# Two edits in a single-core block kernel: the order of work ahead of the first product, and a short product ahead of 31 gate units

## The chip, the core and the metric

The kernel runs on one NeuronCore of a Trainium2 chip. TensorE (PE) multiplies, VectorE (DVE) and ScalarE (ACT) do the elementwise work and read the accumulators in PSUM, GpSimd (POOL) does small work and some loads, SyncE (SP) issues nearly all DMAs. The engines run independent instruction streams and wait for each other on semaphores. The metric is device microseconds for one execution; the profile is of one other execution of the same kernel.

## What is computed

Two transformer blocks, one after the other, on `x` of 256 rows by 1024 columns, in float32. The first block has an RG-LRU recurrent mixer, a SwiGLU feed-forward part (width 2816), a sparse attention with three branches, and a second SwiGLU part. The second block has two kinds of attention, a gated merge, and a squared-ReLU feed-forward part (width 4096). Cut to what the change touches:

```python
def rmsnorm(x, g):
    y = xf * lax.rsqrt(jnp.mean(xf * xf, axis=-1, keepdims=True) + EPS)
    return (y * g).astype(x.dtype)

hn = rmsnorm(h, norm_g[0, 0])
u = hn @ w_in                       # first product of the kernel
...
u = h @ w_gu; g, v = u[..., :D_FF], u[..., D_FF:]
return (jax.nn.silu(g) * v) @ w_down          # SwiGLU, twice
...
h = jnp.square(jax.nn.relu(x @ w_ff1)); ff = h @ w_ff2   # second block
```

## The kernel before

Every large product is made of three products of halves. A float32 matrix is split into a high part, rounded to the float32r format that TensorE multiplies at full rate, and a low part, the rest; the sum is high·high + high·low + low·high (`three`, L621). The activations stay on chip, turned so that the contraction lies on partitions: `xth` and `xtl` (high, low), 8 chunks of 128 partitions by 256 rows. `hth` and `htl` are the same for the hidden layer of a feed-forward part.

**Weights are streamed in units** of 128 by 2048 floats (1 MB). SP loads unit u into `raw[u % 4]`; ACT rounds it into `whi[u % 3]`; DVE subtracts and writes `wlo[u % 3]`; TensorE waits for `low_done` (`take`, L615) and uses both. Each unit's DMA waits until DVE is done with the unit four places before. The order of the units is written out in a list; each engine's program then walks through the same list, so the order of instructions on an engine is the order of the code.

**The head.** SP loads `x` in two tiles of 128 rows and then the first four units; ACT's queue loads the constants `cst` (identity, masks, tables) and the vectors `vec`. ACT squares tile 0 in two halves (`square`, the sums go to `stat`), POOL raises the mean to the power -1/2 (`root`, L540), DVE and ACT each scale one half of the tile into `zn` (`first_norm`, L1375 on ACT and L1931 on DVE); the same follows for tile 1. POOL's program is `root(0)`, then the rounding of the first unit (L555, the one unit that POOL rounds), then `root(1)` (L556). TensorE turns 16 blocks of `zn` by products with the identity (`to_T`, L721; these are the products of L613), ACT and DVE write `xth` and `xtl` from PSUM (`evac_T`), and then the first unit is multiplied: 32 products with its high part, chunk by chunk as `xth` and `xtl` come, and 16 with its low part, as soon as DVE has made that. DVE casts the two masks and the identity to bf16 (L2040 to L2042) ahead of everything else.

**The feed-forward parts** (`ffn`, L742, twice; `ffn_relu`, L787, once). A block b of 256 hidden columns takes three units in `ffn`: gate and up, each 48 products with 128 stationary weights and 256 moving columns (`project_T`, L627), and down, 24 products with 512 moving columns (`accumulate`, L641). On TensorE the three follow each other: gate, up, then the down product of the block before, then the next gate. `ffn_relu` has one such 48-product unit and one accumulation per block. In `ffn` block 1 has two other things between: ahead of its gate unit a product of a matrix of ones (`rep`), ahead of its up unit four transposes. From b = 2 on the gate unit stands directly behind an accumulation. In `ffn_relu` that is so from b = 3 on.

The functions that the diff touches and what calls them:

Of the kernel before, what the change touches and what calls it, by code (L numbers as in the profile page):

```python
# [123 lines left out]
def build(nc, a, out):  # L124
    with ExitStack() as top:
# [3 lines left out]
        def semaphore(name):  # L129
            return top.enter_context(nc.semaphore(name))  # L130
# [9 lines left out]
        s_b2 = semaphore("second_inputs_landed")  # L140
        s_ln1 = semaphore("ln1_landed")
        s_ln2 = semaphore("ln2_landed")
        s_out = semaphore("out_stored")
# [361 lines left out]
        def sync_program(sp):  # L505
            for t in range(NT):
                sp.dma_start(xres[:, t, :], a["x"][0, P * t:P * (t + 1), :]).then_inc(s_x[t], 16)
            zeroed = 0
            for u, (kind, src) in enumerate(units):
# [8 lines left out]
                elif kind == "pair":  # L518
                    for dst, piece in pair_pieces(src, raw[slot]):
                        sp.dma_start(dst, piece).then_inc(raw_landed[slot], 16)  # L520
                else:
                    p_, k_, n_ = src.shape
                    dst = raw[slot][0:p_, 0:k_ * n_].rearrange("p (k n) -> p k n", n=n_)
                    sp.dma_start(dst, src).then_inc(raw_landed[slot], 16)
            for t in range(NT):
# [7 lines left out]
        def gpsimd_program(pool):  # L533
# [16 lines left out]
            pool.memset(ones[:, :], 1.0).then_inc(sig["half_set"], 1)  # L550
            root(0)

            pool.wait_ge(sig["zn_dve"], 1)
            pool.wait_ge(raw_landed[0], raw_at[0])
            pool.tensor_copy(whi[0][:, :], raw[0][:, :]).then_inc(sig["rounded_first"], 1)  # L555
            root(1)  # L556
            pool.memset(xb[:, :, 0:CONV - 1], 0.0).then_inc(sig["zero_pad"], 1)
# [41 lines left out]
            for i, nm in enumerate(("ln1_g_2", "ln1_b_2")):  # L599
                pool.dma_start(bc[:, i, :], a[nm][0:1, :].to_broadcast([P, D])).then_inc(s_ln1, 16)  # L600
            root_ln(0)
            pool.wait_ge(sig["x3_done"], 4)
            for i, nm in enumerate(("ln2_g_2", "ln2_b_2")):
                pool.dma_start(bc[:, i, :], a[nm][0:1, :].to_broadcast([P, D])).then_inc(s_ln2, 16)
            root_ln(1)


        def tensor_program(pe):
# [18 lines left out]
            def project_T(hi, lo, bank, srch, srcl, nk=KD, wcols=256, chunks=(0, 1), offs=(0, S), xt=None):  # L627
# [3 lines left out]
                for j, off in zip(chunks, offs):  # L631
# [6 lines left out]
                    xt = None  # L638
                return m

            def accumulate(i, hi, lo, lh, ll, c0, first, last, aside=None):  # L641
# [100 lines left out]
            def ffn(f, n, j, acc, turn_next):  # L742
# [17 lines left out]
                for b in range(1, nb + 1):  # L760
                    if b < nb:
                        hi, lo = take(("gu", f, b, 0))
                        if b >= 3:
                            pe.wait_ge(sig["gate_scaled"], 10 * f + b - 2)
                        elif b == 2:
                            pe.wait_ge(sig["h_made"], m0 + 2)
                        project_T(hi, lo, GATE_BANK[b % 2], xth, xtl).then_inc(sig["unit_used"], 1)
                        if b == 1:
# [18 lines left out]
            def ffn_relu(n):  # L787
# [32 lines left out]
                for b in range(2, nb):  # L820
                    hi, lo = take(("gate", 2, b))
                    pe.wait_ge(sig["act_gate"], 24 + b - 1)
                    project_T(hi, lo, 4 + 2 * (b % 2), xth, xtl).then_inc(sig["unit_used"], 1)
                    if b == 2:
# [10 lines left out]
            pe.wait_ge(sig["xt_lo"], 2)  # L835
            pe.wait_ge(sig["rounded_first"], 1)
            first_hi, first_lo = (x[0][:, :].rearrange("p (k n) -> p k n", n=256) for x in (whi, wlo))
            first_out = [banks[FIRST_BANK[j]][:, 0:S] for j in range(2)]
            for k in range(KD):
                for x, signal in ((xth, "xt_hi"), (xtl, "xt_lo")):  # L840
                    pe.wait_ge(sig[signal], k + 1)
# [509 lines left out]
        def scalar_program(act):  # L1351
# [23 lines left out]
            def first_norm():  # L1375

                for t in range(NT):
                    for n in range(2):
                        act.wait_ge(s_x[t], 16)
                        square(t, n)  # L1380
                    act.wait_ge(sig["rstd_done"], t + 1)
                    act.wait_ge(sig["squared"], 2 * t + 2)
# [88 lines left out]

            act.dma_start(cst[:, 0:NCST], a["constants"]).then_inc(s_cst, 16)
            act.dma_start(vec[:, :], a["vectors"]).then_inc(s_vec, 16)
# [424 lines left out]
        def vector_program(dve):  # L1898
# [12 lines left out]
            def split_ahead(key, beyond=2):  # L1911

                while split_next[0] <= min(U[key] + beyond, NU - 1):
# [3 lines left out]
                    r, h, l = raw[u % N_RAW][0:np_], hi_of(u)[0:np_], lo_of(u)[0:np_]  # L1917
                    dve.wait_ge(*((sig["rounded"], u) if u else (sig["rounded_first"], 1)))
                    tt(l[:, 0:n], r[:, 0:n], h[:, 0:n].bitcast(F32), ALU.subtract).then_inc(sig["low_done"], 1)
# [117 lines left out]


            dve.wait_ge(s_cst, 16)
            dve.tensor_copy(causal_b[:, :], c_("causal", P))  # L2040
            dve.tensor_copy(chunk_b[:, :], c_("chunk", P))
            dve.tensor_copy(ident_b[:, :], c_("ident", P)).then_inc(sig["consts_cast"], 1)  # L2042
            first_norm()
            evac_T(0, xth, xtl, "g00")
# [659 lines left out]
            def tile_norm(t, ln, acc, landed, between=None):  # L2704
# [11 lines left out]
                if t == 0:  # L2716
                    dve.wait_ge(landed, 32)
                ks = []
# [15 lines left out]

            tile_norm(0, 0, 4, s_ln1)
            tile_norm(1, 0, 4, s_ln1, lambda: x3_low(0))
            x3_low(1)
            ffn_relu(FF2)
            for t in range(NT):
                tile_norm(t, 1, 5, s_ln2)  # L2740

# [66 lines left out]
```

## Time and profile before

| | us |
|---|---|
| median of 3 timed runs | 1108.16 (1106.07 to 1110.04) |
| the profiled execution | 1109.04 |
| span of its records on the core | 1107.2 |
| TensorE busy in the span | 1073.6 (97%) |
| VectorE, ScalarE, GpSimd busy | 713.7, 563.6, 32.7 |

The span runs from the first to the last instruction of the program; 1.84 us of the execution lie around it. All times in the views below count from the span's start. TensorE's products overlap each other in the records, since they are pipelined: what a product costs is the distance from its start to the start of the next, not its duration. The views read are the page (busy shares, chain), the timeline of single instructions, sums over windows, and the DMA issues.

### The profile page before, as it was taken

What the parts mean: (1) busy time and instruction counts of PE and PEld (TensorE: products, weight loads), DVE (VectorE), ACT (ScalarE), POOL (GpSimd) and SP (SyncE); (2) the same over time, 40 slices, a digit from 0 to 9 for tenths busy, and PEclk for the clock granted to TensorE, in tenths of its full rate; (3) what the DMA queues carried; (4) which work ended last, traced back from release to release, by engine and by line L of the source; (5) the groups of instructions that cost most, each with busy time, mean ns of one, the idle gap of its engine ahead of it and who ended that gap; (6) DMA issues with size and microseconds to landing.
All of it is one profiled execution on the core that took longest, in us unless ns stands there. A gap on an engine that the chain in (4) does not pass through costs nothing.

```text
span 1107.2 us, 17256 instructions
## 1 busy us (share of the span) xinstructions
PE 1073.6 (97%) x7210; PEld 977.6 (88%) x7210; DVE 713.7 (64%) x937; ACT 563.6 (51%) x798; POOL 32.7 (3%) x46
## 2 busy tenths in 40 slices
PE   5999999999999999998999999999999998999997
PEld 5998889999988998776899999997789988999996
DVE  5878865555568866764575554575657686555556
ACT  5899664443456554653553454454456444444441
POOL 1100010000000000000100000000000100000000
PEclk9999999999999999999999999999999998999999
DMA  6645656556545873002575555555343563655531
GB/s 210 208 142 201 210 157 232 189 172 203 183 132 151 235 234 127 1 1 72 149 266 188 190 191 190 191 178 165 118 147 117 188 222 113 212 197 180 198 138 38
DMA packets 127868, 183.61 MB, mean 166 GB/s; under 512 B 7040, under 2 KB 103488, under 8 KB 127664
## 3 DMA queue, kind: packets, MB, share of 16 engines
q1 hardware_dynamic: 126272, 178.08, 49.1%
q0 software_dynamic: 1232, 4.08, 1.4%
q8 instruction: 57, 0.93, 0.3%
q10 hardware_dynamic: 288, 0.36, 0.1%
q14 instruction: 19, 0.16, 0.0%
HBM read 181.45 MB, written 1.05 MB: 165 GB/s over the span
## 4 chain that ended last, share of the span: by engine, by line
PE 86%; DVE 7%; ACT 4%; issue 1%; DMA 1%; POOL 0%; SPq 0%; DVEq 0%; ACTq 0%; POOLq 0%
PE bank L610 83%; PE bank L613 4%; DVE wlo L1903 2%; ACT whi L1369 1%; ACT L1356 1%; DVE xres L1909 1%; DMA raw<-in_a_w_in 1%; DVE xc L1909 1%; ACT work L1356 1%; DVE bn L2711 0%; DVE rr L2101 0%; ACT rr L1356 0%; DVE xtl L1903 0%; DVE ii L1903 0%; ACT ii L1356 0%
## 5 line engine op out<-in xcount | busy, mean ns | idle before, releaser
L1903 DVE TENSOR_TENSOR wlo<-raw,whi 128x2048 fp32r<-128x2048 f32 (+2 forms) x173 | 389.2, 2255 | 213.6 <-ACT whi L1369 213.4
L1369 ACT CAST whi<-raw 128x2048 fp32r<-128x2048 f32 (+4 forms) x172 | 322.4, 1880 | 170.3 <-PE bank L610 170.2
L610 PE MATMUL bank<-xth,whi 128*128 128x256 f32 x1280 | 359.9, 282 | 2.4 <-DVE wlo L1903 0.9
L610 PE MATMUL bank<-xtl,whi 128*128 128x256 f32 x1280 | 357.2, 280 | 0.0
L610 PE MATMUL bank<-xth,wlo 128*128 128x256 f32 x1280 | 355.3, 279 | 0.0
L610 PEld LDWEIGHTS bank<-xth,whi 128*128 128x128 f32 x1280 | 240.7, 189 | 5.9 <-issue 2.7
L610 PEld LDWEIGHTS bank<-xth,wlo 128*128 128x128 f32 x1280 | 242.7, 190 | 0.0
L610 PEld LDWEIGHTS bank<-xtl,whi 128*128 128x128 f32 x1280 | 240.7, 189 | 1.3
L610 PE MATMUL bank<-whi,xth 128*128 128x512 f32 (+2 forms) x208 | 81.2, 400 | 4.5 <-DVE xtl L1903 4.5
L610 PE MATMUL bank<-wlo,xth 128*128 128x512 f32 (+2 forms) x208 | 78.4, 386 | 0.0
L1356 ACT ACTIVATE pb<-bank,nm 128x128 f32<-128x128 f32 (+1 forms) x96 | 39.7, 419 | 71.0 <-DVE nm L2600 31.6
L610 PE MATMUL bank<-whi,hth 128*128 128x512 f32 (+1 forms) x192 | 60.2, 381 | 0.0
L610 PE MATMUL bank<-whi,htl 128*128 128x512 f32 (+1 forms) x192 | 60.0, 380 | 0.0
L610 PE MATMUL bank<-wlo,hth 128*128 128x512 f32 (+1 forms) x192 | 60.0, 380 | 0.0
L610 PE MATMUL bank<-whi,xtl 128*128 128x512 f32 (+2 forms) x208 | 59.2, 388 | 0.0
L1356 ACT ACTIVATE work<-work 128x512 f32<-128x512 f32 (+1 forms) x21 | 13.3, 632 | 83.7 <-DVE work L1903 83.7
L610 PEld LDWEIGHTS bank<-whi,xth 128*128 128x128 f32 x208 | 40.6, 196 | 14.2 <-issue 6.9
L610 PE MATMUL bank<-whi,mh 128*128 128x512 f32 x160 | 52.0, 390 | 0.0
L610 PE MATMUL bank<-wlo,mh 128*128 128x512 f32 x160 | 51.9, 389 | 0.0
L610 PE MATMUL bank<-whi,ml 128*128 128x512 f32 x160 | 51.8, 389 | 0.0
L610 PEld LDWEIGHTS bank<-wlo,xth 128*128 128x128 f32 x208 | 40.7, 196 | 6.5
L610 PEld LDWEIGHTS bank<-whi,xtl 128*128 128x128 f32 x208 | 40.0, 195 | 7.0
(277 smaller groups left out, 1449.1 us busy)
## 6 DMA issues: line engine op xcount, KB each, us to landing
raw<-in_ffn_w_gu SPq DMA_DIRECT2D x40, 1024.0 KB, 5.1
raw<-in_w_ff SPq DMA_DIRECT2D x32, 1024.0 KB, 5.3
raw<-in_ffn_w_down SPq DMA_DIRECT2D x22, 1024.0 KB, 5.0
raw<-in_w_in SPq DMA_DIRECT2D x20, 1024.0 KB, 5.1
raw<-in_a_w_in SPq DMA_DIRECT2D x12, 1024.0 KB, 6.3
raw<-in_b_w_q SPq DMA_DIRECT2D x8, 792.0 KB, 5.1
raw<-in_a_w_out SPq DMA_DIRECT2D x6, 1024.0 KB, 4.9
raw<-in_kv_w SPq DMA_DIRECT2D x6, 1024.0 KB, 5.2
```

Of the source, the lines that this page charges most:

```text
L610: return pe.matmul(out_, lhs, rhs, start=start, stop=stop, skip_group_check=True)
L613: return pe.transpose(out_, x, ident[0:n, 0:n])
L1356: return act.activation(out_, x, func, bias=bias, scale=scale, accum_out=accum)
L1369: act.copy(hi_of(u)[0:np_, 0:n], raw[u % N_RAW][0:np_, 0:n]).then_inc(sig["rounded"], 1)
L1903: return dve.tensor_tensor(out_, x, y, op)
L1909: return dve.scalar_tensor_tensor(out_, x, s, y, op0, op1)
```

## The change

Two things that have nothing to do with each other.

**In the head.** ACT squares both tiles before it scales either. On POOL both `root` calls stand ahead of the rounding of the first unit; that rounding waits for both of DVE's scalings (`zn_dve` 2, before 1) and is made in two halves of 1024 columns. SP loads the first unit in two halves on two semaphores, and TensorE waits for each half where it needs it (chunks 0 and 4) and no longer for the whole ahead of chunk 0. The constants go from ACT's queue to SP's, behind `x`. DVE's three casts come behind its scalings. Two semaphores for the layer norm rows late in the kernel become one, which frees the one that the second half needs.

POOL's program in the head before (`rstd` is the root, `whi` the first unit, `xb` a buffer's padding):

```order
L550 MEMSET ones 128x128
L540 ISA
L540 TENSOR_TENSOR rstd<-stat,half 128x1
L555 CAST whi<-raw 128x2048
L540 TENSOR_TENSOR rstd<-stat,half 128x1
L557 MEMSET xb 128x12x3
```

And now:

```order
L555 MEMSET ones 128x128
L545 ISA
L545 TENSOR_TENSOR rstd<-stat,half 128x1 x2
L561 CAST whi<-raw 128x1024
L563 CAST whi<-raw 128x1024
L564 MEMSET xb 128x12x3
```

The second root stands ahead of the rounding, which is now two instructions of half the size. ACT's program before, from its first DMA to the first write of `xth`:

```order
L1472 DMA cst<-in_constants 128x548
L1473 DMA vec<-in_vectors 128x160
L1356 ACT_TABLE_LOAD
L1356 ACTIVATE work,stat<-xres 128x512 x2
L1356 ACTIVATE work<-xres,rstd 128x512
L1356 ACTIVATE work,stat<-xres 128x512 x2
L1356 ACTIVATE work<-xres,rstd 128x512
```

And now (`work,stat` is a squaring, `work<-xres,rstd` a scaling):

```order
L1489 DMA vec<-in_vectors 128x160
L1372 ACT_TABLE_LOAD
L1372 ACTIVATE work,stat<-xres 128x512 x4
L1372 ACTIVATE work<-xres,rstd 128x512 x2
```

The four squarings stand together ahead of the two scalings, and one DMA is gone.

**In the feed-forward parts.** A product of the bf16 identity with 32 of its own columns is put ahead of the gate unit, into the first 32 columns of the bank that this unit then overwrites; nobody reads it. It stands in both `ffn` for b = 2 to 10 (18 products) and in `ffn_relu` for b = 3 to 15 (13 products), 31 in all. TensorE's program in the first `ffn` before, at the end of an accumulation and the start of the next gate unit:

```order
L610 MATMUL bank<-whi,hth 128x512 x2
L610 MATMUL bank<-wlo,hth 128x512 x2
L610 MATMUL bank<-whi,htl 128x512 x2
L610 MATMUL bank<-xth,whi 128x256
L610 MATMUL bank<-xtl,whi 128x256
L610 MATMUL bank<-xth,wlo 128x256
```

And now:

```order
L617 MATMUL bank<-whi,hth 128x512 x2
L617 MATMUL bank<-wlo,hth 128x512 x2
L617 MATMUL bank<-whi,htl 128x512 x2
L617 MATMUL bank<-ident_b 128x32
L617 MATMUL bank<-xth,whi 128x256
L617 MATMUL bank<-xtl,whi 128x256
L617 MATMUL bank<-xth,wlo 128x256
```

One row is new; nothing else moves there. The diff, without the semaphore's renaming late in the kernel:

```diff
 # SP
             for t in range(NT):
                 sp.dma_start(xres[:, t, :], a["x"][0, P * t:P * (t + 1), :]).then_inc(s_x[t], 16)
+            sp.dma_start(cst[:, 0:NCST], a["constants"]).then_inc(s_cst, 16)
...
-                    sp.dma_start(dst, src).then_inc(raw_landed[slot], 16)
+                    if u == 0:
+                        sp.dma_start(dst[:, 0:4, :], src[:, 0:4, :]).then_inc(raw_landed[0], 16)
+                        sp.dma_start(dst[:, 4:8, :], src[:, 4:8, :]).then_inc(s_raw0b, 16)
+                    else:
+                        sp.dma_start(dst, src).then_inc(raw_landed[slot], 16)
...
 # POOL
             root(0)
-
-            pool.wait_ge(sig["zn_dve"], 1)
+            root(1)
+
+            pool.wait_ge(sig["zn_dve"], 2)
             pool.wait_ge(raw_landed[0], raw_at[0])
-            pool.tensor_copy(whi[0][:, :], raw[0][:, :]).then_inc(sig["rounded_first"], 1)
-            root(1)
+            pool.tensor_copy(whi[0][:, 0:1024], raw[0][:, 0:1024]).then_inc(sig["rounded_first"], 1)
+            pool.wait_ge(s_raw0b, 16)
+            pool.tensor_copy(whi[0][:, 1024:2048], raw[0][:, 1024:2048]).then_inc(sig["rounded_first"], 1)
...
 # TensorE
+            def step_aside(bank):
+
+                mm(banks[bank][:, 0:32], ident_b[:, :], ident_b[:, 0:32], True, True)
...
+                        if b >= 2:
+                            step_aside(GATE_BANK[b % 2])
                         project_T(hi, lo, GATE_BANK[b % 2], xth, xtl).then_inc(sig["unit_used"], 1)
...
+                    if b > 2:
+                        step_aside(4 + 2 * (b % 2))
                     project_T(hi, lo, 4 + 2 * (b % 2), xth, xtl).then_inc(sig["unit_used"], 1)
...
-            pe.wait_ge(sig["rounded_first"], 1)
...
             for k in range(KD):
+                if k % 4 == 0:
+                    pe.wait_ge(sig["rounded_first"], k // 4 + 1)
...
 # ACT, first_norm
                         square(t, n)
+                for t in range(NT):
                     act.wait_ge(sig["rstd_done"], t + 1)
...
-            act.dma_start(cst[:, 0:NCST], a["constants"]).then_inc(s_cst, 16)
             act.dma_start(vec[:, :], a["vectors"]).then_inc(s_vec, 16)
...
 # DVE
-                    dve.wait_ge(*((sig["rounded"], u) if u else (sig["rounded_first"], 1)))
+                    dve.wait_ge(*((sig["rounded"], u) if u else (sig["rounded_first"], 2)))
...
+            first_norm()
             dve.wait_ge(s_cst, 16)
             dve.tensor_copy(causal_b[:, :], c_("causal", P))
             dve.tensor_copy(chunk_b[:, :], c_("chunk", P))
             dve.tensor_copy(ident_b[:, :], c_("ident", P)).then_inc(sig["consts_cast"], 1)
-            first_norm()
             evac_T(0, xth, xtl, "g00")
```

## Rows read from the trace of the kernel before

**Rows 1.** The page: shares of the chain that ended last, by engine.

```profile
PE 86%; DVE 7%; ACT 4%; issue 1%; DMA 1%; POOL 0%; SPq 0%; DVEq 0%; ACTq 0%; POOLq 0%
```

**Rows 2.** Timeline of the head: start, duration, engine, line, operation (SPq issues a DMA).

```profile
0.73 0.86 SPq L507 DMA_DIRECT2D xres<-in_x  x2
...
5.46 0.63 ACT L1356 ACTIVATE work<-xres 128x512 f32<-128x512 f32 x1 [2.52 <-DMA xres<-in_x]
...
8.53 1.94 PE L613 MATMUL bank<-cst,work 128*128 128x128 f32 x8 [8.53 <-ACT work L1356]
...
8.95 0.61 ACT L1356 ACTIVATE work<-xres 128x512 f32<-128x512 f32 x1
...
9.69 0.21 DVE L1906 TENSOR_SCALAR stat<-stat 128x1 f32<-128x1 f32 x1 [1.50 <-ACT work L1356]
...
10.23 1.89 POOL L555 CAST whi<-raw 128x2048 fp32r<-128x2048 f32 x1 [2.55 <-DMA raw<-in_a_w_in]
...
12.08 0.56 POOL L540 TENSOR_TENSOR rstd<-stat,half 128x1 f32<-128x1 f32 x1
...
12.67 0.72 ACT L1356 ACTIVATE work<-xres,rstd 128x512 f32<-128x512 f32 x1 [3.01 <-POOL rstd L540]
...
13.53 1.94 PE L613 MATMUL bank<-cst,work 128*128 128x128 f32 x8 [3.07 <-ACT work L1356]
...
15.52 0.80 PE L610 MATMUL bank<-xth,whi 128*128 128x256 f32 x2
...
17.73 6.68 DVE L1903 TENSOR_TENSOR wlo<-raw,whi 128x2048 fp32r<-128x2048 f32 x3
...
18.24 0.63 PE L610 MATMUL bank<-xth,whi 128*128 128x256 f32 x2
...
18.99 0.39 PE L610 MATMUL bank<-xth,whi 128*128 128x256 f32 x2
...
20.80 1.98 PE L610 MATMUL bank<-xth,wlo 128*128 128x256 f32 x16
```

**Rows 3.** DMA issue of the second half of x: KB, us to landing.

```profile
xres<-in_x SPq DMA_DIRECT2D x1, 512.0 KB, 5.9
```

**Rows 4.** Stretches, products that read xth (two in three): window, length, busy (count).

```profile
43.70:54.57 10.87, 10.87 (x64) 1.00 0.48 150
...
156.91:162.46 5.55, 5.55 (x32) 1.00 0.51 185
...
184.67:195.96 11.29, 11.29 (x64) 1.00 0.55 186
...
738.87:755.40 16.53, 16.53 (x96) 1.00 0.62 208
...
820.55:823.46 2.91, 2.91 (x16) 1.00 0.68 237
...
824.79:827.60 2.81, 2.81 (x16) 1.00 0.21 15
...
842.02:844.93 2.91, 2.91 (x16) 1.00 0.14 10
...
933.22:938.78 5.56, 5.56 (x32) 1.00 0.66 200
...
944.70:950.34 5.64, 5.64 (x32) 1.00 0.60 208
```

**Rows 5.** Two accumulations by windows, products that read whi: window, length, busy (count).

```profile
162.46:167.91 5.45, 4.28 (x17) 1.00 0.61 192
...
179.22:184.66 5.44, 4.28 (x17) 1.00 0.61 197
```

**Rows 6.** Timeline of TensorE: a bf16 weight load (PEld) and bf16 products.

```profile
442.34 0.10 PEld L610 LDWEIGHTS bank<-causal_b,ident_b 128*128 128x128 bf16 x1 [0.24 <-issue]
...
442.77 0.27 PE L610 MATMUL bank<-causal_b,ident_b 128*128 128x256 bf16 x1
...
820.46 0.28 PE L610 MATMUL bank<-chunk_b,ident_b 128*128 128x128 bf16 x2
```

More of the change, by code:

```diff
@@ L140, in build @@
         s_b2 = semaphore("second_inputs_landed")
-        s_ln1 = semaphore("ln1_landed")
-        s_ln2 = semaphore("ln2_landed")
+        s_ln = semaphore("layer_norm_rows_landed")
+        s_raw0b = semaphore("raw0_second_half_landed")
         s_out = semaphore("out_stored")
@@ L599, in gpsimd_program @@
             for i, nm in enumerate(("ln1_g_2", "ln1_b_2")):
-                pool.dma_start(bc[:, i, :], a[nm][0:1, :].to_broadcast([P, D])).then_inc(s_ln1, 16)
+                pool.dma_start(bc[:, i, :], a[nm][0:1, :].to_broadcast([P, D])).then_inc(s_ln, 16)
             root_ln(0)
@@ L603, in gpsimd_program @@
             for i, nm in enumerate(("ln2_g_2", "ln2_b_2")):
-                pool.dma_start(bc[:, i, :], a[nm][0:1, :].to_broadcast([P, D])).then_inc(s_ln2, 16)
+                pool.dma_start(bc[:, i, :], a[nm][0:1, :].to_broadcast([P, D])).then_inc(s_ln, 16)
             root_ln(1)
@@ L2716, in tile_norm @@
                 if t == 0:
-                    dve.wait_ge(landed, 32)
+                    dve.wait_ge(s_ln, landed)
                 ks = []
@@ L2733, in x3_low @@
                        ALU.subtract).then_inc(sig["xt_lo"], 1)
-            tile_norm(0, 0, 4, s_ln1)
-            tile_norm(1, 0, 4, s_ln1, lambda: x3_low(0))
+            tile_norm(0, 0, 4, 32)
+            tile_norm(1, 0, 4, 32, lambda: x3_low(0))
             x3_low(1)
@@ L2739, in vector_program @@
             for t in range(NT):
-                tile_norm(t, 1, 5, s_ln2)
+                tile_norm(t, 1, 5, 64)
         block = top.enter_context(nc.Block())
```

## The prediction

> **What bounds the kernel now.** I read the chain of waits by engine first [rows 1]: 86% of the time to the end runs through TensorE, and transfers have 1%. So a gain has to shorten TensorE's own stream or a place where it stands still. I looked for these two apart. Where it stands still the timeline of the head says [rows 2]: the first real product, with `xth`, begins at 15.52 us, and of the time before it TensorE works only on two groups of transposes, at 8.53 and at 13.53. The reader should see why the second group is so late. The sums of squares of tile 1 are there when DVE's small operation begins at 9.69, but POOL is in the rounding of the first unit from 10.23 to 12.12, for which it had been waiting until that unit landed, and so takes the root at 12.08 only; the two scalings follow at 12.67, the transposes at 13.53.
>
> How fast it goes where it does not stand still I read from stretches that begin with the first product of a piece and end with the start of whatever follows [rows 4]. The same product (128 stationary weights, 256 moving columns, all at a granted clock of 1.00) has two pitches. In the recurrent mixer 96 of them take 10.87 us, 113.3 ns each. In the first SwiGLU part a gate and an up unit, again 96, take 11.30 us (184.67 to the accumulation at 195.97), 117.8 ns each, and in the last part a single unit of 48 takes 5.65 us. Within a stretch the pitch does not change once it is set: 144 products behind the product of ones at 738.87 take 16.53 us, 114.8 ns each with the way in. What stands ahead of a stretch sorts them. All 31 gate units that stand directly behind an accumulation run at 117.8. Seven whole units stand behind something short (passes with ones, four transposes, a value product) and all seven run at 113.3 after a few products; the first and the last of the three behind transposes take 5.55 and 5.56 us for 48 (156.91, 933.22), the way in included. Behind short bf16 products, in pieces of 24, it is not so sure: of seven pieces that follow without a pause four end at 113.3 and three at 117.8 (the first fast one 2.81 us, the first and the last slow one 2.91 each). I do not know what sets the pitch; I take it as two ways in which weight loads and products can run side by side, chosen on the way in and then kept.
>
> **The head, step by step.** The squares of tile 0 begin at 5.46, when its half of `x` has landed, and take 0.63 each [rows 2]. Those of tile 1 now follow at once, if its half is there: it was issued at about 1.16 (the second of two issues from 0.73 to 1.59) and needed 5.9 [rows 3], so 7.06; with the constants behind it instead of beside it, perhaps sooner. The third square thus begins between 6.72 and 7.06, the fourth between 7.35 and 7.69. Before, DVE's operation began 0.74 after the fourth square did (8.95 to 9.69); now 8.09 to 8.43. From there it is 0.3 to the root, now that POOL is free (an estimate: its own 0.21 and a semaphore), and 0.59 from the root's start to the scalings (12.08 to 12.67), so these may begin at 8.97 to 9.31. ACT scales tile 0 in front of that, from about 8.1 or 8.4, for 0.72, which puts the first transposes at 8.9 to 9.2 (before 8.53, so 0.4 to 0.7 later). That costs nothing as long as tile 1 was the late one. Its scaling ends at 9.7 to 10.0; the first group of transposes occupies TensorE for 1.7 (its 1.94 less the overlap) until 10.6 to 10.9. So the second group begins at 10.6 to 10.9 instead of 13.53, and the first product 1.99 later as before: 12.6 to 12.9 instead of 15.52. I take 2.8 us.
>
> What could be late next: the rounding. POOL starts it when DVE has scaled tile 1, at 9.5 to 9.8; the first half of the unit is half of the transfer and lands well before the whole, for which POOL's wait ended just ahead of 10.23. Two halves of 0.95 (half of 1.89) end at 10.8 and 11.8, ahead of 12.6. DVE's three casts now stand between its last scaling and the evacuation, some 0.6 us in a gap of about 1.5. The low half of the first unit came 2.2 us after its operation began at 17.73, so at about 19.95 (a third of the 6.68 for three), while TensorE began on it at 20.80; both move together. The constants now come behind `x` in one queue; the same bytes lie ahead of them and they are due at 8.9. Nothing in the chain behind 15.52 waits for a transfer that runs free of the engines' own order (1% in all, the first unit's landing within it), so the 2.8 stays to the end.
>
> The clock is the unknown of this part. Two products that begin at 18.24 still last 0.63, two at 18.99 0.39, and sixteen at 20.80 take 1.98: the lower level (1.2 GHz) ends between them, with TensorE on products without a pause since 15.52; sixteen products began in the 3.47 us before 18.99, 0.217 each. If after the change the clock rises equally long after the first product, the gain is 2.8. If it rises at the same moment, 28 of the first 32 products run at 0.217 us, the low half starts near 19.3 instead of 20.80, and the gain is 1.5. If it rises ahead of the products, the low half of the unit binds, at 17.15 plus a semaphore, and the gain is 3.5.
>
> **The short products.** Each one breaks the stream. Its weight load is bf16, 0.10 us under the product before it [rows 6], so it is hidden; the next weight load, of the gate unit, can only begin when the short product has begun. I charge 0.03 from the short product's start to the unit's (two bf16 products at 820.46 are followed by the unit at 820.55 [rows 6, 4]), and the way in as measured. If the stretch then goes at 113.3: gate and up take 5.55 + 0.03 + 5.44 (half of 10.87) = 11.02 instead of 11.30. An accumulation behind a fast stretch takes 5.45 instead of 5.44 [rows 5]. So 0.27 for each of 18 pairs, 4.9. In the last part the accumulation follows the single unit: 5.58 instead of 5.65, less 0.01, 0.06 for each of 13, 0.8. Together 5.7. If the stretch stays at 117.8 a piece of 24 takes 2.91 instead of 24 x 117.8 = 2.83; with the 0.03 that is 0.11 for each of 31, a loss of 3.4. The dearest reading is that the unit must wait for the short product to end: two bf16 products last 0.28 [rows 6], and with 0.08 for the way in it is 0.36. The cost per short product lies between -0.27 and +0.36, and I take the short pitch, since the seven whole units of this very code all found it.
>
> Nothing else moves there: the chain runs through TensorE alone there, and 0.27 less in the 16.74 us of a pair with its accumulation (11.30 + 5.44) does not use up the slack that ACT and DVE have on the page. The merged semaphore late in the kernel costs nothing, since nobody waited for the rows.
>
> The sum against the profiled execution: 1109.04 - 2.8 - 5.7 = 1100.5. That execution lies 0.88 above the median of the timed runs, so 1108.16 - 8.5 = 1099.7.
>
> **The rivals.** First: the way in decides by chance, as in the seven bf16 pieces. With half of the pairs and units fast, the short products give 2.85 - 1.7 = 1.1, and the time is 1104.2. For it speaks that a bf16 product stands ahead of all three slow pieces; against it that the 18 pairs are alike in slot, bank and preceding stream, so that one outcome for all is likelier than a mixture.
>
> Second: the change doesn't do what it is for. The pitch belongs to something else (the preceding 512-column stream may leave its mark past one short product), all stretches stay at 117.8, and 3.4 lost meets 2.8 won: 1108.8. The Trainium skill, "TensorE: Matmul & The Clock Gate", section "Back-to-back issue gap", knows one isolated spacing for a width, N/2.4 + 2.5 ns, an estimate of 109 ns for 256 columns, and its section "Wait — 56ns, not 53.3ns?" says that starts are never closer than about 25 ns; by these a short product could only add, at least 31 x 25 ns = 0.8, and the time would be 1106.2. The trace disagrees with one spacing: 113.3 and 117.8 stand in it for one shape.
>
> Third, on the other side: the break costs more than a way in. The place is the same 31 borders, the price the 0.36 of a drained stream with the long pitch kept; 11.2 - 2.8 makes it 1116.6. It decides from a net 0.20 per border on ((2.8 + 3.3) / 31). Against it: at 820.55 the unit began long before the bf16 products' 0.28 were over.
>
> Fourth: the short pitch, but a head that gives only 1.5, because the clock rises at the old moment or `x` lands later behind other issues: 1108.16 - 7.2 = 1101.0.
>
> **How the numbers follow.** Forecast 0.55, the mixture 0.22, no flip 0.13, the dear break 0.05, the poor head 0.05. What a measurement of this kernel can tell from no change is about 0.3%, 3.3 us: below 1104.8 lies the forecast, the poor head, and a good half of the mixture (0.13), together 0.73; the rest of the mixture and no flip are the 0.22 within; 0.05 above. The forecast's own range is 1097.2 to 1102.8: a head of 1.5 to 3.5, short products that give 4.9 to 6.5 if the way in is shorter in places, and a median that moves by 1. With the mixture and the near edge of no flip it is 1097.0 to 1107.5.
>
> **What would show it.** In the head: POOL's second root ahead of its rounding, near 8.7; the two groups of transposes back to back; the first product at 12.6 to 12.9; low products of the first unit near 18. A rounding that ends behind 12.6 or a first product that waits for it would prove that step wrong. In the feed-forward parts: pairs of 11.02 us between the short product and the accumulation, that is 113.3 ns a product. Pairs of 11.4 mean that the pitch did not flip; pairs of both kinds mean chance. If units between accumulation and accumulation in the last part got longer while those in the first two got shorter, the way in is dearer than 0.14.

## The result, and the profile after

The changed kernel took 1095.95 us (median of 4 runs, 1094.11 to 1096.07) beside 1107.15 for the kernel before in the same comparison; the ratio is 0.9891, with a 95% interval of 0.9868 to 0.9914. That is faster by 1.1%, as forecast in direction, but 3.75 us below the predicted 1099.7 and 1.05 below the range, which began at 1097.0. The profiled execution took 1096.07, its span is 1094.1 us instead of 1107.2.

The chain by engine, from the page after, answers to [rows 1]: TensorE holds 90% of it instead of 86%.

```profile
PE 90%; DVE 6%; ACT 1%; issue 1%; DMA 0%; DVEq 0%; ACTq 0%
```

This difference does not come from the change. The same two kernels in a second execution (both are among the experiments below) have it the other way round, the kernel before 90% and the changed kernel 87%:

```profile
PE 90%; DVE 6%; ACT 1%; issue 1%; DMA 1%; POOL 0%; SPq 0%; DVEq 0%; ACTq 0%; POOLq 0%
PE 87%; DVE 7%; ACT 4%; issue 1%; DMA 0%; DVEq 0%; ACTq 0%
```

The timeline of the head after, for [rows 2] (start, duration, engine, line, operation):

```profile
4.84 0.63 ACT L1372 ACTIVATE work<-xres 128x512 f32<-128x512 f32 x1 [2.39 <-DMA xres<-in_x]
...
6.19 0.63 ACT L1372 ACTIVATE work<-xres 128x512 f32<-128x512 f32 x1
...
6.82 0.61 ACT L1372 ACTIVATE work<-xres 128x512 f32<-128x512 f32 x1
...
7.55 0.21 DVE L1922 TENSOR_SCALAR stat<-stat 128x1 f32<-128x1 f32 x1
7.85 0.55 POOL L545 TENSOR_TENSOR rstd<-stat,half 128x1 f32<-128x1 f32 x1 [0.79 <-DVE stat L1922]
...
8.23 3.55 PE L620 MATMUL bank<-cst,work 128*128 128x128 f32 x16 [8.23 <-ACT work L1372]
...
8.43 0.72 ACT L1372 ACTIVATE work<-xres,rstd 128x512 f32<-128x512 f32 x1 [0.30 <-POOL rstd L545]
...
8.98 1.10 POOL L561 CAST whi<-raw 128x1024 fp32r<-128x1024 f32 x1 [0.59 <-DVE work L1922]
...
10.03 1.04 POOL L563 CAST whi<-raw 128x1024 fp32r<-128x1024 f32 x1
...
11.92 0.50 PE L617 MATMUL bank<-xth,whi 128*128 128x256 f32 x2
...
16.47 1.76 PE L617 MATMUL bank<-xth,wlo 128*128 128x256 f32 x13 [0.64 <-DVE wlo L1919]
```

The four squares stand in one row, POOL takes its second root at 7.85 instead of 12.08, the sixteen transposes are one group, and the first product starts at 11.92 instead of 15.52. What ends last before the low products now is DVE (the 0.64 in brackets). The issue of the second half of `x` [rows 3] lands after 5.0 us instead of 5.9:

```profile
xres<-in_x SPq DMA_DIRECT2D x1, 512.0 KB, 5.0
```

Two stretches behind short products, read as in [rows 4]: window, length, busy of TensorE with its count; then the same of the weight loads, DVE and ACT, the granted clock, the share of the DMA engines and GB/s. A pair takes 10.98 instead of 11.29, a single unit of the last part 5.53 instead of 5.64; the short product's own 0.04 lies ahead of the window.

```profile
164.16:175.14 10.98, 10.98 (x64) 9.69 (x64) 0.00 (x0) 0.00 (x0) 1.00 0.87 287
...
1009.55:1015.08 5.53, 5.53 (x32) 4.88 (x32) 0.00 (x0) 0.00 (x0) 1.00 0.60 190
```

The accumulation between them, for [rows 5], all instructions; it goes at the old 5.45:

```profile
175.15:180.60 5.45, 5.45 (x26) 4.32 (x24) 3.82 (x4) 2.43 (x2) 0.00 (x0) 1.00 0.62 197
```

All 31 stretches come to 113.3 ns a product. A block of pair and accumulation takes 16.48 us instead of 16.74, one of the last part 11.04 instead of 11.09 (sums of rows 4 and 5 of both kernels).

Where the 13.1 us between the two profiled spans lie, by the starts of the same products in both traces:

| product | before | after | gained up to here |
|---|---|---|---|
| first low product of the first unit | 20.80 | 16.47 | 4.33 |
| first product of ones, behind the recurrent mixer | 150.67 | 146.88 | 3.79 |
| the same in the second SwiGLU part | 546.76 | 539.48 | 7.28 |
| behind that part | 738.62 | 728.94 | 9.68 |
| last value product of the second attention | 861.34 | 851.74 | 9.60 |
| end of the span | 1107.24 | 1094.06 | 13.18 |

The head keeps 3.8. Nine blocks of a SwiGLU part give 9 x 0.267 = 2.4, twice, and thirteen of the last part 13 x 0.055 = 0.7. That is 9.3. The remaining 3.9 fall between the second and third row (1.1: 1.4 near 432, less 0.3 lost again between 515 and 546) and behind the fifth (2.9, near 917; 0.1 is lost between the fourth and the fifth). Near 432 and near 917 are the places where the kernel before was at the lower clock and the kernel after was not. Windows of all engines; the column behind the five busy times is the granted clock. Before:

```profile
431.84:435.25 3.41, 3.37 (x14) 2.93 (x15) 2.07 (x6) 1.40 (x2) 0.00 (x0) 0.50 0.50 176
510.34:513.75 3.41, 3.38 (x8) 2.73 (x9) 2.29 (x1) 0.83 (x1) 0.00 (x0) 0.50 0.00 0
916.53:923.36 6.83, 6.05 (x28) 6.08 (x29) 4.85 (x10) 0.00 (x0) 2.09 (x3) 0.50 0.05 7
```

After, the only such stretch between the head and the tail:

```profile
503.08:506.49 3.41, 3.41 (x10) 2.63 (x9) 2.29 (x1) 0.45 (x1) 0.00 (x0) 0.50 0.00 0
```

### The profile page after: what moved, and what is told of

It is laid out like the page before. It is cut to its first block, busy times and chain, and to the rows that moved or that the text cites. A ratio compares the mean times of both kernels' runs of the same rounds, so it can differ in the third digit from the quotient of the medians.

```text
span 1094.1 us, 17321 instructions
## 1 busy us (share of the span) xinstructions
PE 1063.4 (97%) x7241; PEld 960.8 (88%) x7241; DVE 713.9 (65%) x937; ACT 563.8 (52%) x798; POOL 32.9 (3%) x47
## 3 DMA queue, kind: packets, MB, share of 16 engines
HBM read 181.45 MB, written 1.05 MB: 167 GB/s over the span
## 4 chain that ended last, share of the span: by engine, by line
PE 90%; DVE 6%; ACT 1%; issue 1%; DMA 0%; DVEq 0%; ACTq 0%
PE bank L617 87%; PE bank L620 4%; DVE wlo L1919 2%; DVE xres L1925 1%; ACT work L1372 0%; DVE bn L2727 0%; DVE rr L2117 0%; DMA xres<-in_x 0%; DVE xtl L1919 0%; ACT whi L1385 0%; DVE ii L1919 0%; DVE xtl L1925 0%; DVE o L1919 0%; DVE bank L1919 0%; DVE ahead_lo L1919 0%
## 5 line engine op out<-in xcount | busy, mean ns | idle before, releaser
L617 PE MATMUL bank<-xtl,whi 128*128 128x256 f32 x1280 | 352.9, 277 | 0.0
L617 PEld LDWEIGHTS bank<-xth,wlo 128*128 128x128 f32 x1280 | 239.5, 188 | 0.8 <-DVE wlo L1919 0.8
```

The costliest lines, as they stand in the source:

```text
L617: return pe.matmul(out_, lhs, rhs, start=start, stop=stop, skip_group_check=True)
```

## The experiments

**Does the gain consist of its two parts?** One kernel is the changed one without the short products, the other the kernel before with them:

```diff
# head alone (from the changed kernel)
-                        if b >= 2:
-                            step_aside(GATE_BANK[b % 2])
-                    if b > 2:
-                        step_aside(4 + 2 * (b % 2))
# short products alone (from the kernel before): step_aside and the same lines with +
```

> The change without its 31 short products. Theory A (the head gives 3.8 us, the short products 5.5, and the other 3.9 us between the two profiles are stretches at the lower granted clock behind waits late in the kernel, which fall in one execution and not in another whatever the change does): 1103.3 us, ratio to before 0.9965; the first product near 12 us, the first weight unit done about 3.8 us earlier than before, pairs of gate and up units at 11.30 us. Rival B (the change itself keeps the clock up late in the kernel, through the moved head): about 1099.5 us, ratio 0.993, and no stretch at the lower clock near 430 and 910 us in the profile, however often it is run. Rival C (the head as forecast, 2.8 us): 1104.4 us.

> The kernel before with the 31 short products and nothing else. Theory A: 31 of 31 stretches behind a short product at 113.3 ns a product, 18 blocks of 16.48 us instead of 16.75 and 13 of 11.04 instead of 11.10, so 5.5 us less: 1101.6 us, ratio 0.995. Rival B (the clock late in the kernel belongs to the short products): 1097.8 us, ratio 0.9915. If the flip needed the moved head, some of the 31 would stay at 117.8 and the time would lie between 1101.6 and 1110.

The head alone: 1103.98 (9 runs), ratio 0.9968 (0.9957 to 0.9979). The short products alone: 1100.2 (6 runs), ratio 0.9942 (0.9925 to 0.9958). The head's ratio, 3.5 us (2.3 to 4.8), does not part the 3.8 of Theory A from the 2.8 of Rival C; the trace above does. The product of the ratios is 0.9910, 10.0 us. By its ratio the kernel with the short products alone gains 6.4 us (4.7 to 8.3), which holds the 5.5 that the blocks add up to. The same pair without and with the short product ahead, products that read `xth`; head alone:

```profile
164.04:175.34 11.30, 11.30 (x64) 9.71 (x63) 0.00 (x0) 0.00 (x0) 1.00 0.82 280
```

Short products alone:

```profile
167.59:178.58 10.99, 10.99 (x64) 9.68 (x64) 0.00 (x0) 0.00 (x0) 1.00 0.83 288
184.07:195.05 10.98, 10.98 (x64) 9.68 (x64) 0.00 (x0) 0.00 (x0) 1.00 0.59 193
```

So the pitch belongs to the short products and not to the head. Nor does the moved head keep the clock up: the head alone has all three places of the kernel before again, for 10.24, 3.41 and 3.41 us.

**Is the rest in the kernel or in the execution?** The kernel before and the changed kernel once more, unchanged.

> The kernel before once more, for its profile. Theory A: stretches at the lower clock behind the waits near 431, 510 and 914 us are there in one execution and not in another, so that this profile differs from the first in at least one of them. Rival B: all of them stand where they stood, at about 432, 510 and 917 us.

> The changed kernel once more, unchanged. Theory A (the head gives 3.8, the short products 5.5, and what lay beyond that was stretches at the lower clock that come and go by execution): over more runs the gain shrinks to 9.3, a median of 1097.5 to 1098.5 beside a before of 1107.4, ratio 0.991 to 0.992; in its profile the first product at 11.8 to 12.0, all 31 units behind short products at 113.3 ns a product, and lower-clock stretches at other places or of another length than the one at 503.08. Rival C (the change also removes something late in the kernel for good): 1096 again, ratio 0.989, and again only one stretch of 3.4 at the lower clock.

The kernel before: one run, 1104.87, span 1103.1. It holds one stretch at the lower clock:

```profile
501.80:508.63 6.83, 5.87 (x27) 5.06 (x26) 3.15 (x10) 1.57 (x6) 0.00 (x0) 0.50 0.01 4
```

With nothing near 432 and 917, it reaches the last value product 1.48 earlier than the first execution and the end 4.17 earlier. The changed kernel: 1097.31 (6 runs, 1095.74 to 1101.98), ratio 0.9919 (0.9903 to 0.9935), span 1094.6. These two spans, both without stretches near 432 and 917, differ by 8.5.

So in the kernel before these stretches come and go by execution, as Theory A has it. The changed kernel's second profile does not show that: it has again one stretch alone, at the old place, as Rival C has it, though by time (0.9919) Theory A is right.

```profile
503.52:506.93 3.41, 3.34 (x8) 2.69 (x9) 2.29 (x1) 0.88 (x1) 0.00 (x0) 0.50 0.00 0
```

Its timed runs show it. Their mean granted clock was 0.997 or 0.998 in all four of the first comparison (1094.11 to 1096.07 us). Of these six it was 0.997 in two (1095.74 and 1096.6) and 0.992 to 0.994 in four (1097.17 to 1101.98). So the change does not remove the lower clock for good. Whether it makes it rarer stays open: six of the ten runs of the changed kernel have 0.997 or more, two of the six with the short products alone, none of the nine with the head alone, and none of the 32 timed runs of the kernel before in the later comparisons (0.990 to 0.996).

In this execution the changed kernel lost time in another place, the mixer: the first product came at 11.86, against 11.92 in the first, and yet the product of ones at 147.73 instead of 146.88. The same 96 products of the mixer (two units), products with `xth`, in the first execution after:

```profile
39.87:50.74 10.87, 10.87 (x64) 9.59 (x64) 0.00 (x0) 0.00 (x0) 1.00 0.49 158
```

And in this one:

```profile
40.63:51.93 11.30, 11.30 (x64) 9.83 (x64) 0.00 (x0) 0.00 (x0) 1.00 0.39 117
```

One program, two executions, 113.3 and 117.8 ns. From 30 to 84 us all units stood at 117.8 in four of the eleven profiles with the new head or a variant of it, and in none of the three with the old one. It costs some 0.9; whether the new head makes it likelier, eleven against three do not tell.

**Which part of the head gives more than forecast?** The constants back on ACT's queue beside `x`; and apart from that, the first unit loaded and rounded whole:

```diff
# constants
-            sp.dma_start(cst[:, 0:NCST], a["constants"]).then_inc(s_cst, 16)
...
+            act.dma_start(cst[:, 0:NCST], a["constants"]).then_inc(s_cst, 16)
# whole unit
-                    if u == 0:
-                        sp.dma_start(dst[:, 0:4, :], src[:, 0:4, :]).then_inc(raw_landed[0], 16)
-                        sp.dma_start(dst[:, 4:8, :], src[:, 4:8, :]).then_inc(s_raw0b, 16)
-                    else:
-                        sp.dma_start(dst, src).then_inc(raw_landed[slot], 16)
+                    sp.dma_start(dst, src).then_inc(raw_landed[slot], 16)
...
-            pool.tensor_copy(whi[0][:, 0:1024], raw[0][:, 0:1024]).then_inc(sig["rounded_first"], 1)
-            pool.wait_ge(s_raw0b, 16)
-            pool.tensor_copy(whi[0][:, 1024:2048], raw[0][:, 1024:2048]).then_inc(sig["rounded_first"], 1)
+            pool.tensor_copy(whi[0][:, :], raw[0][:, :]).then_inc(sig["rounded_first"], 2)
```

> The changed kernel with the transfer of the constants back on ACT's queue, where it runs beside x. Theory A (the constants behind the stream are worth the 0.6 to 0.9 by which x lands sooner): x lands at 5.3 to 5.7 and 6.9 to 7.2 as in the kernel before, the transposes begin near 9.1 instead of 8.23, the first product at 12.6 to 12.9 instead of 11.92, the clock still up by then; time +0.9, ratio to the kernel before 0.992 to 0.993. Rival (the order of squares and roots alone gives the 3.6 and the landing of x is hidden): first product at 11.9, no difference in time.

> The changed kernel with the first unit loaded and rounded in one piece again, squares, roots and constants as changed. Theory A (the halves only keep the rounding off the path by about its own length): rounding from 10.1 to 12.0, first product at 12.1 instead of 11.92, low products of the first unit 0.2 to 0.9 later than 16.47, time +0.2 to +0.9. Rival (the halves carry the head's gain): first product near 13, time +1.5 or more.

With the constants beside `x`: 1099.17 (5 runs), ratio 0.9924 (0.9911 to 0.9936), which does not part from 0.9919; the trace does. Its head:

```profile
7.07 0.63 ACT L1371 ACTIVATE work<-xres 128x512 f32<-128x512 f32 x1 [0.22 <-DMA xres<-in_x]
...
9.11 3.65 PE L619 MATMUL bank<-cst,work 128*128 128x128 f32 x16 [9.11 <-ACT work L1371]
...
12.80 0.80 PE L616 MATMUL bank<-xth,whi 128*128 128x256 f32 x2
...
13.83 0.63 PE L616 MATMUL bank<-xth,whi 128*128 128x256 f32 x2
...
14.61 0.40 PE L616 MATMUL bank<-xth,whi 128*128 128x256 f32 x2
...
17.35 0.85 PE L616 MATMUL bank<-xth,wlo 128*128 128x256 f32 x5
```

The third square waits for `x` until 7.07 (6.19 with the constants behind it), and everything in the head follows 0.88 later. This does not hang on one execution: the first square begins at 4.58 to 4.91 in the ten profiles with the constants behind `x`, and at 5.31 to 5.70 in the four with them beside it. At the product of ones behind the mixer it is 148.66, against 147.73 in the execution above with the same long pitch in the mixer: 0.93. One point of the expectation missed: the lower clock lasted until past 13.83 (two products 0.63, then 0.40 at 14.61). It cost nothing here, for the low products follow the first one by 4.55 us in both kernels (17.35 less 12.80, 16.47 less 11.92): DVE's low half binds.

With the unit whole, 1098.18 (4 runs), ratio 0.9924 (0.9896 to 0.9951): no verdict by time. In its trace:

```profile
10.12 1.89 POOL L557 CAST whi<-raw 128x2048 fp32r<-128x2048 f32 x1 [1.67 <-DMA raw<-in_a_w_in]
...
12.12 0.77 PE L611 MATMUL bank<-xth,whi 128*128 128x256 f32 x2 [0.19 <-DVE xtl L1919]
...
13.54 0.63 PE L611 MATMUL bank<-xtl,whi 128*128 128x256 f32 x2
...
14.18 4.48 DVE L1913 TENSOR_TENSOR wlo<-raw,whi 128x2048 fp32r<-128x2048 f32 x2
...
16.81 1.41 PE L611 MATMUL bank<-xth,wlo 128*128 128x256 f32 x11
```

The whole rounding ends at 12.01, and the first product starts 0.20 later than with the halves; 0.05 of that is the landing of `x` (first square at 4.89 against 4.84). The low products start 0.34 later, as much as Theory A allowed, but not through the halves: DVE begins its low half at 14.18 against 14.13. In this execution two products still last 0.63 at 13.54, where they last 0.39 with the halves, so here TensorE itself is late with the 32 high products. At the next unit 0.05 are left (18.72 against 18.67), at the product of ones 0.08 (146.96 against 146.88). The halves keep the rounding off the path of the first product, and gain nothing that lasts.

**What sets the pitch?** No short products in these four; in each accumulation, but not in those that end a sum, one product of 512 columns is split into two of 256: the last, the one before it, the eighteenth (six behind it), the sixth (eighteen behind it).

```diff
                             for n in ns:
-                                m = mm(banks[2 * t + n][:, :], xl, wh[:, j, 512 * n:512 * n + 512], False, en)
+                                if t == NT - 1 and j == 1 and n == 1 and not last:      # the last
+                                    for c in range(2):
+                                        m = mm(banks[2 * t + n][:, 256 * c:256 * c + 256], xl,
+                                               wh[:, j, 512 * n + 256 * c:512 * n + 256 * c + 256], False, en)
+                                else:
+                                    m = mm(banks[2 * t + n][:, :], xl, wh[:, j, 512 * n:512 * n + 512], False, en)
# before last: n == 0; eighteenth: t == NT - 1, j == 0, n == 1; sixth: t == 0, j == 0, n == 1
```

> The moved head, no short product; instead the last product of each accumulation is made as two of 256 columns, so that the gate unit follows 256-column products without a break. Theory A1 (what leaves the long pitch behind is that the first weight load of the unit has a 512-column product to run ahead under; a 256-column one before it leaves the short pitch): all gate and up units at 113.3 without a way in, 10.88 us for a pair instead of 11.02, another 0.11 x 31 = 3.4 us over the short products less one more weight load each that is hidden: 1103.3 - 5.5 - 3.4 = 1094.4 us. Theory A2 (only a break, in which a weight load comes late, changes the pitch): pairs stay at 11.30 and the time is that of the moved head alone, 1103.3 us.

> A control for the kernel in which the last 512-column product of each accumulation was split in two: here the one before the last is split instead, so the next unit follows a 512-column product directly; no short products in it. Theory A1 (a unit takes the long pitch when it is entered directly from a 512-column product): gate and up pairs at 117.8 ns a product, a block of a pair and its accumulation 16.7 us or a little more. Rival (two more, narrower products anywhere in the accumulation do it): 113.3 ns and 16.36 us. The time is that of the kernel with the head alone by A1, about 1104; 1094.4 by the rival.

> No short products; in each accumulation of 24 products the eighteenth is split in two of 256 columns, so that six products of 512 columns stand between it and the next unit. Theory A1 (the width of the product directly ahead decides) has fallen with the control before. Theory A2 (a narrower product shifts the distance between weight loads and products by some ns, and that shift outlives products of 512 columns): the unit behind goes at 113.3 ns, a block 16.4 us. Rival A3 (the products of 512 columns lose the shift again, one of them does not yet): 117.8 ns, a block 16.75 to 16.85 us.

> The same with the sixth product of the accumulation split, eighteen of 512 columns behind it. Theory A2: 113.3 ns and a block of 16.4 us. Rival A3: 117.8 ns and 16.75 to 16.85 us. If six products leave the shift and eighteen lose it, the two kernels differ.

The pair behind it in each, products with `xth`. The last split:

```profile
164.02:174.91 10.89, 10.89 (x64) 9.59 (x64) 0.00 (x0) 0.00 (x0) 1.00 0.85 289
```

The one before the last:

```profile
164.11:175.00 10.89, 10.89 (x64) 9.52 (x63) 0.00 (x0) 0.00 (x0) 1.00 0.86 289
```

The eighteenth:

```profile
163.88:175.18 11.30, 11.30 (x64) 9.71 (x63) 0.00 (x0) 0.00 (x0) 1.00 0.81 278
```

The sixth:

```profile
163.93:175.23 11.30, 11.30 (x64) 9.70 (x63) 0.00 (x0) 0.00 (x0) 1.00 0.82 278
```

Each kernel has the same answer at all 31 places: 113.3, 113.3, 117.8, 117.8. The second row refutes A1, by which the product directly ahead decides: that one has 512 columns there, and the unit is fast. The third refutes A2, by which the shift outlives any number of them. A3 stands for these places: a narrow product leaves something that outlives one product of 512 columns and not six. What it is stays open. With the last one split there is also no break to pay: a block takes 16.36 us instead of 16.48, and the kernel 1094.41 (4 runs), ratio 0.9882 (0.9869 to 0.9895), against 1094.4 expected. That the two agree so closely is luck in part: the changed kernel's two medians differ by 1.4. The three others had one run each, 1097.02, 1102.06 and 1106.39.

**The price of a break that wins nothing**: a second short product in each pair, ahead of the up unit.

```diff
+                        if b >= 2:
+                            step_aside(UP_BANK[b % 2])
                         project_T(hi, lo, UP_BANK[b % 2], xth, xtl).then_inc(sig["unit_used"], 1)
```

> The changed kernel with a second short product in each of the 18 pairs, ahead of the up unit, where the pitch is 113.3 already: the price of a break that wins nothing. By the way in at the gate units (the start 0.04 behind the short product, the second product 0.20 behind the first, then some 0.01 more): 0.13 to 0.15 for each, a pair 11.15 instead of 11.02 us and a block 16.61 to 16.63 instead of 16.48, 2.5 us in all. Rival (a drained stream, the dear break of the prediction): 0.36 for each, a block of 16.84. Rival (the break can also throw the stream back to 117.8): blocks of two lengths.

A block takes 16.64, that is 0.16 more (0.13 to 0.15 expected), with no unit thrown back to 117.8; one run, 1100.01. A block, all engines:

```profile
164.93:181.57 16.64, 16.64 (x124) 15.47 (x124) 11.55 (x8) 7.30 (x6) 0.00 (x0) 1.00 0.76 254
```

And where the price lies, TensorE's timeline at a second short product:

```profile
170.52 0.19 PE L617 MATMUL bank<-ident_b 128*128 128x32 bf16 x1
170.56 0.37 PE L617 MATMUL bank<-xth,whi 128*128 128x256 f32 x1
170.76 0.28 PE L617 MATMUL bank<-xtl,whi 128*128 128x256 f32 x1
```

The unit starts 0.04 behind the short product, which is not waited for, but its second product only 0.20 later, 0.09 more than the pitch; the next few cost the rest.

**The best version**: the split last products, and also the last product of the slab ahead of a unit (`qa`) that stood at 117.8 in every kernel.

```diff
+                    if after == 3 and (t, hf, k) == (1, 1, 3):
+                        for c in range(2):
+                            m = mm(o[:, 256 * c:256 * c + 256], xl[:, 7, P:2 * P], wh[:, 3, 256 * c:256 * c + 256],
+                                   False, True)
+                        continue
```

> The changed head, no short products, the last product of each accumulation split in two, and also the last product of the slab ahead of the first qa unit, whose unit stands at 117.8 in every kernel so far. Expected: blocks of 16.36 us, the qa unit 5.44 instead of 5.65 us; the time that of the kernel with the split alone, less 0.2: 1094.2, ratio to the kernel before 0.988, and 2 to 3 us below the changed kernel. Rival (the splits only move time, for instance into stretches at the lower clock): the changed kernel's ratio of 0.989 to 0.992.

1093.28 (4 runs, 1091.55 to 1096.48), ratio 0.9875 (0.9850 to 0.9901): as good as the split alone, within the intervals. But the added split missed. Products with `xth`: a pair, the `qa` unit, and the three units behind the product of ones that follows it.

```profile
165.17:176.06 10.89, 10.89 (x64) 9.62 (x64) 0.00 (x0) 0.00 (x0) 1.00 0.85 289
721.82:727.47 5.65, 5.65 (x32) 4.89 (x32) 0.00 (x0) 0.00 (x0) 1.00 0.87 295
727.72:744.85 17.13, 17.13 (x96) 14.86 (x96) 0.00 (x0) 0.00 (x0) 1.00 0.62 206
```

The unit stays at 5.65, and the 144 products behind it, 16.53 before [rows 4], lost 0.60: they went at 117.8 behind the product of ones, behind which they went at 113.3 in the thirteen other profiles. So a narrow product is not always enough. The added split won nothing, and the version to keep is the split in the accumulations alone.

## Why the prediction missed

**The step that failed is the head's term**, 2.8 forecast and 3.8 measured in the first trace. The mechanism was right, and one gain in it was left out. The working has the constants behind `x` "perhaps sooner" and gives that no price; it kept `x` at 5.46 and 7.06. By the experiment with the constants the order of squares and roots, with the rounding in halves, leads to a first product at 12.80, inside the forecast's 12.6 to 12.9: 2.7 gained. The constants behind `x` give 0.88 more. They ran beside `x`, and that was a term to be bounded like the others: the 5.9 of [rows 3] was a landing with them beside it. The links of the working held: 0.73 from the last square to DVE's operation (0.74 forecast), 0.30 to the root (0.3), 0.58 to the scaling (0.59), 3.69 from the first transposes to the first product (1.7 + 1.99). The halves of the rounding took 1.10 and 1.04 instead of 0.95 each, and ended at 11.07, ahead of the first product, as worked out. A head of 3.8 alone would have left the time at 1098.7, inside the range; for the rest see the sum below.

**The clock** was feared too much. The forecast's case "if it rises ahead of the products, the low half binds" came true in the first trace of the changed kernel. With the constants on ACT's queue the clock rose later, and the low half bound all the same. With the unit whole TensorE's own products ended last, at a price of 0.3 that was gone at the next unit. So of the rival of the poor head neither part came: no late clock cost anything that lasted, and `x` landed sooner, not later.

**The short products** were sized right: 5.5 against 5.7, with 31 of 31 at the short pitch. By the price of a break of 0.16 and 96 products 4.5 ns faster, 0.43, a pair should win 0.27; it did. Of the rivals, chance, no flip and the dear break of 0.36 are refuted for these places.

The ground for choosing the short pitch was weaker than it looked, though. The prediction counts seven whole units behind something short, all seven at the short pitch. The same trace has an eighth, behind transposes, that begins at 874.40, and it has the long one:

```profile
874.40:880.12 5.72, 5.72 (x32) 1.00 0.24 59
```

In the second execution of the kernel before two of the seven have the long pitch, the one behind the value products and the last one behind transposes (5.55 and 5.56 us in the first execution):

```profile
859.89:865.63 5.74, 5.74 (x32) 1.00 0.30 121
928.88:934.64 5.76, 5.76 (x32) 1.00 0.71 193
```

That last unit has the long pitch in seven of the fourteen profiles. So something short ahead does not decide by itself, and that all 31 borders went one way was more than these rows promised: luck in part. What the reading took for a choice made on the way in and kept is confirmed inside a stretch; what makes the choice is known only as far as the four splits show. The Trainium skill, "TensorE: Matmul & The Clock Gate", section "Back-to-back issue gap", gives N/2.4 + 2.5 ns for an isolated product, an estimate of 109 ns for 256 columns, and says that in a stream weight load and product set the spacing together. The runs lie above that estimate, and at two spacings for one width, 113.3 and 117.8 ns.

**The sum and its margin.** Of the 3.75 between forecast and measurement, 1.0 is the head; 1.0 is the base, which I took at 1108.16 and which stood at 1107.15 in this comparison (1107.37, 1106.83 and 1107.83 in later ones); the short products gave 0.2 less. So 1.9 remain, which are the 11.2 of the timed runs less the 9.3 of the terms by trace. The range allowed a shift of 1 for medians of a few runs, and that was too little: two measurements of the changed kernel differ by 1.4 (1095.95 and 1097.31), and the lower is the one whose four runs all had a granted clock of 0.997 or more. It should have asked what else differs between executions of one program. The two of the kernel before differ by 4.17: 1.48 up to the last value product, with the stretch near 432 there or not, and 2.69 behind it, with the one near 917. The granted clock in the trace of before showed these places, and the working never looked at it. Between two spans without them the change gives 8.5, with the changed kernel's mixer at the long pitch, which costs 0.85; the sum of the terms gives 9.3. These agree, and what the timed runs of the first comparison have beyond them goes with the clock. Whether that was luck or the change also makes the lower clock rarer stays open.

## What to carry to other kernels

A transfer taken out from beside the one that is waited for is a gain with a price, even if it was never late itself: ask of each edit in a head what the shared queues gain. Where a stretch of equal products shows two pitches, look for what stands ahead; dividing one wide product at the border can do what an extra product does, without the break, though it did not at one of the borders here. The pitch that one execution shows at a place need not be that of the next. And before a sum of a few us is set beside one profiled execution, look in its clock row for stretches that another execution may not have.

## What the runs showed of the hardware

- One shape of product, 128 weights by 256 columns, has two pitches at full clock, 113.3 and 117.8 ns. Behind 24 products of 512 columns it is the long one (31 of 31); a product of 32 bf16 columns between, or two of 256 columns with at most one of 512 behind them, gives the short one (31 of 31 each); with six or eighteen of 512 behind them it is the long one again. At the `qa` unit two of 256 columns ahead left the long one (5.65 us for 48).
- The same program entered its first mixer at 113.3 in one execution and at 117.8 in another, with a difference of 0.9 us behind it. Single units late in the kernel change in the same way, 5.55 to 5.74 behind value products and 5.56 to 5.76 behind transposes.
- Stretches at a granted clock of 0.50 late in the kernel come and go by execution: none, 3.41 or 10.24 us near 430, and none, 3.41 or 6.83 near 915, in kernels with and without the change. Two executions of the kernel before, one with those near 432 and 917 and one without, end 4.17 us apart. One stretch of 3.41 to 13.65 us between 495 and 514 stands in all fourteen profiles.
